# Feed-forward entries with tile 0 multiplied in two parts, old x and y

**Profile.** The page is one execution under the profiler, slowest core; times in us unless marked ns, Lnnn a source line. Parts: engine busy times, 40 slices in busy tenths (PEclk is TensorE's granted clock), DMA queues, the critical chain, the costliest instruction groups (busy, mean ns, idle before and its releaser), DMA issues.

```text
span 2613.9 us, 51649 instructions
## 1 busy us (share of the span) xinstructions
PE 2581.0 (99%) x21931; PEld 2459.9 (94%) x21931; DVE 1529.9 (59%) x1896; ACT 1168.2 (45%) x1576; POOL 302.8 (12%) x305
## 2 busy tenths in 40 slices
PE   8999999999999999999999999999999999999999
PEld 8999988999999986799999999799999999879999
DVE  5556856654655545565465554565456549757554
ACT  5335645443443444443353443343344446545443
POOL 1000015100100145010010000010020000052000
PEclk9999999999999999999999999999999999999999
DMA  6445525454554546444454465364454455235543
GB/s 217 162 144 175 164 70 155 149 168 141 170 170 140 191 136 182 143 152 156 150 177 161 145 189 159 119 181 161 145 178 161 143 180 176 71 116 171 166 142 113
DMA packets 415979, 404.24 MB, mean 155 GB/s; under 512 B 14851, under 2 KB 412015, under 8 KB 415439
## 3 DMA queue, kind: packets, MB, share of 16 engines
q1 hardware_dynamic: 411556, 397.36, 48.4%
q0 software_dynamic: 4096, 4.20, 0.5%
q10 hardware_dynamic: 144, 0.07, 0.0%
HBM read 385.20 MB, written 16.39 MB: 154 GB/s over the span
## 4 chain that ended last, share of the span: by engine, by line
PE 96%; DVE 2%; ACT 1%; issue 1%; DMA 0%; SPq 0%; DVEq 0%; ACTq 0%
PE psum L384 24%; PE psum L385 24%; PE psum L386 23%; PE psum L608 2%; PE psum L612 2%; PE psum L609 2%; PE psum L2933 1%; PE psum L1240 1%; PE psum L2946 1%; PE psum L2971 1%; PE psum L1283 1%; PE psum L479 1%; PE psum L1337 0%; PE psum L1254 0%; PE psum L2131 0%
## 5 line engine op out<-in xcount | busy, mean ns | idle before, releaser
L366 DVE TENSOR_TENSOR w_lo<-raw,w_hi 128x2048 fp32r<-128x2048 f32 (+3 forms) x361 | 743.6, 2060 | 539.8 <-ACT w_hi L349 539.4
L349 ACT ACTIVATE w_hi<-raw 128x2048 fp32r<-128x2048 f32 (+2 forms) x349 | 597.2, 1711 | 822.8 <-PE psum L386 777.2
L384 PE MATMUL psum<-xn_hi,w_hi 128*128 128x288 f32 x3232 | 960.9, 297 | 1.5 <-DVE xn_lo L3237 0.9
L385 PE MATMUL psum<-xn_lo,w_hi 128*128 128x288 f32 x3232 | 953.5, 295 | 0.0
L386 PE MATMUL psum<-xn_hi,w_lo 128*128 128x288 f32 x3232 | 950.3, 294 | 0.0
L384 PEld LDWEIGHTS psum<-xn_hi,w_hi 128*128 128x128 f32 x3232 | 605.5, 187 | 7.1 <-DVE g_cbuf L1691 2.9
L386 PEld LDWEIGHTS psum<-xn_hi,w_lo 128*128 128x128 f32 x3232 | 608.6, 188 | 0.0
L385 PEld LDWEIGHTS psum<-xn_lo,w_hi 128*128 128x128 f32 x3232 | 606.5, 188 | 0.7
L385 PE MATMUL psum<-h_lo,w_hi 128*128 128x288 f32 x1408 | 415.5, 295 | 0.0
L386 PE MATMUL psum<-h_hi,w_lo 128*128 128x288 f32 x1408 | 414.9, 295 | 0.0
L384 PE MATMUL psum<-h_hi,w_hi 128*128 128x288 f32 x1408 | 414.8, 295 | 0.0
(11 more groups left out here) (615 smaller groups left out, 3097.9 us busy)
## 6 DMA issues: line engine op xcount, KB each, us to landing
raw<-w_ffn_up SPq DMA_DIRECT2D x175, 1024.0 KB, 5.1
raw<-w_ffn_down SPq DMA_DIRECT2D x64, 768.0 KB, 4.3
raw<-w_ffn_down SPq DMA_DIRECT2D x64, 640.0 KB, 4.0
raw<-gdn_w_in SPq DMA_DIRECT2D x32, 1024.0 KB, 5.7
raw<-mlstm_w_in SPq DMA_DIRECT2D x12, 1024.0 KB, 5.5
raw<-gdn_w_out SPq DMA_DIRECT2D x8, 1024.0 KB, 5.8
raw<-cache_mla_latent SPq DMA_DIRECT2D x64, 128.0 KB, 2.4
a_split<-cache_mla_latent SPq DMA_DIRECT2D x64, 128.0 KB, 2.4
```

The costliest lines, as they stand in the source:

```text
L349: act.activation(spread(w_hi[slot(u, i)], u), packed(raw[u % NRAW], u), ACT.Copy).then_inc(hi_ready, 1)
L366: dve.tensor_tensor(spread(w_lo[slot(u, i)], u), packed(raw[u % NRAW], u), spread(w_hi[slot(u, i)], u).bitcast(F32), ALU.subtract).then_in ...
L384: pe.matmul(out, wh[:, k, c], hi(k), start=st, stop=False)
L385: pe.matmul(out, wh[:, k, c], lo(k), start=False, stop=False)
```

**Starting point.**

| what | value |
|---|---|
| median of 3 runs | 2619.51 us |
| lowest and highest | 2612.88, 2620.73 us |
| the profiled execution: its own time, its span | 2615.56 us, 2613.9 us |
| TensorE (PE) busy | 2581.0 us, 99% |
| weight loads of TensorE (PEld) busy | 2459.9 us, 94% |
| VectorE (DVE) busy | 1529.9 us, 59% |
| ScalarE (ACT) busy | 1168.2 us, 45% |
| GpSimd (POOL) busy | 302.8 us, 12% |
| chain that ended last | PE 96%, DVE 2%, ACT 1%, issue 1% |
| granted TensorE clock | 0.997 of full speed |

**Task.**

```python
for layer in range(DEPTH):
    ng = norm_gains[layer]
    x = x + 0.5 * _rmsnorm(_swiglu(_rmsnorm(x, ng[0]), w_ffn_up[layer, 0], w_ffn_down[layer, 0]), ng[1])
    h = _rmsnorm(x, ng[2])
    ...
    x = x + _rmsnorm(h, ng[3])
    x = x + 0.5 * _rmsnorm(_swiglu(_rmsnorm(x, ng[4]), w_ffn_up[layer, 1], w_ffn_down[layer, 1]), ng[5])
```

**Change tried.** It acts on the feed-forward sublayers behind the first (of twelve sublayers, counted from 0), those with number 2, 3, 5, 6, 8, 9 or 11 (`led`).

- While sublayer n-1 still runs, ScalarE and VectorE split tile 0 of the old x and of y (with the gain of the coming norm) into four extra tiles (`act_lead`, `dve_lead`).
- In the bubble TensorE multiplies both with tile 0 of the weights (`pe_lead`), instead of the 16 filler matmuls: 24 matmuls. Products of old x start the sums in banks 4 to 7; products of y go to banks 0 to 3.
- The entry then takes tiles 1 to 7 only. ScalarE copies the y products to SBUF, VectorE multiplies them by the factor and adds them to banks 4 to 7, behind the entry (`dve_lead_scaled`, `dve_lead_added`).
- Tile 0's new x is made behind tile 7's, ahead of the split of the third unit on VectorE; its low part comes behind that split. The third unit multiplies tile 0 last in its first half. The squares of tiles 0 and 1 come last.
- The gate and value factors of the first pair read the SBUF sums in place of PSUM.

```diff
--- before.py
+++ after.py
@@ -366,7 +366,7 @@
 
-        def pe_unit(pe, u, outs, hi, lo, start, stop, i=0, ready=None, late=0, leave=None):
+        def pe_unit(pe, u, outs, hi, lo, start, stop, i=0, ready=None, late=0, leave=None, first=0):
 
@@ -377,10 +377,10 @@
                 c = slice(m * P, min((m + 1) * P, n))
-                for k in range(nk):
+                for k in (*range(first, nk), *range(first)):
                     if ready is not None and m == 0:
                         ready(k)
-                    st, sp_ = start and k == 0, stop and k == nk - 1
+                    st, sp_ = start and k == first, stop and k == (first - 1) % nk
                     pe.matmul(out, wh[:, k, c], hi(k), start=st, stop=False)
@@ -416,6 +416,13 @@
         entered = lambda n: sum(cuts(m) for m in range(n))
+        led = lambda n: 0 < n < NSUB and subs[n][0] == "ffn"
+        leads = lambda n: sum(led(m) for m in range(n))
+        parts_at = lambda n: entered(n) + 2 * leads(n)
+        first_tile = lambda n: parts_at(n) + KC + 2
+        term_steps = lambda n: entered(n) - entered(1) + 4 * leads(n)
+        lead_rows = {w_: [at(f"lead{w_}_{q}", [P, T], w_ + T * q, F32R) for q in range(4)] for w_ in (18880, 19488)}
+        lead_of = lambda n: lead_rows[18880 if subs[n - 1][0] == "mlstm" else 19488]
         LAST = NSUB - 1
@@ -431,10 +438,13 @@
             done, chunks = steps_before(q), range(2, H if q % 2 == 0 else H - 1)
-            pool.wait_ge(sq_ready, squares_before(q) + (2 if q % 2 else H))
-            pool.tensor_tensor(sq_part, sq[:, 0:2, :], sq[:, 2:4, :], ALU.add).then_inc(sum_step, 1)
+            first = 1 if q % 2 == 0 and led(q // 2) else 0
+            pool.wait_ge(sq_ready, squares_before(q) + (2 if q % 2 else H - first))
+            pool.tensor_tensor(sq_part, sq[:, 2 * first:2 * first + 2, :], sq[:, 2 * first + 2:2 * first + 4, :], ALU.add
+                               ).then_inc(sum_step, 1)
             for j, i in enumerate(chunks):
                 pool.wait_ge(sq_ready, squares_before(q) + i + 1)
+                i = (i + first) % H
                 pool.wait_ge(sum_step, done + j + 1)
@@ -539,7 +549,93 @@
 
+        def act_lead(act, n):
+
+            if not led(n):
+                return
+            l, g, (x_hi, _, y_hi, _) = subs[n][1], pre_gain(subs[n]), lead_of(n)
+            act.activation(x_hi[:], x[:, 0, :], ACT.Copy, scale=gain(l, g, 0)).then_inc(xhi_ready, 1)
+            act.wait_ge(y_copied, H * (n - 1) + 1)
+            act.activation(y_hi[:], y[:, 0, :], ACT.Copy, scale=gain(l, g, 0)).then_inc(xhi_ready, 1)
+
+        def dve_lead(dve, n):
+
+            if not led(n):
+                return
+            l, g, (x_hi, x_lo, y_hi, y_lo) = subs[n][1], pre_gain(subs[n]), lead_of(n)
+            for i, (src, hi, lo) in enumerate(((x, x_hi, x_lo), (y, y_hi, y_lo))):
+                dve.wait_ge(xhi_ready, parts_at(n) + i + 1)
+                dve.scalar_tensor_tensor(out=lo[:], in0=src[:, 0, :], scalar=gain(l, g, 0), in1=hi[:].bitcast(F32),
+                                         op0=ALU.mult, op1=ALU.subtract).then_inc(xlo_ready, 1)
+
+        def pe_lead(pe, n):
+
+            u0 = ubase[n]
+            pe.wait_ge(lo_ready, u0 + 1)
+            pe.wait_ge(second_lo_ready, n + 1)
+            pe.wait_ge(xlo_ready, parts_at(n) + 2)
+            x_hi, x_lo, y_hi, y_lo = lead_of(n)
+
+            def term(g, m, bank, hi, lo, stop):
+                wh, wl = entry_weights(n, g)
+                pe.matmul(psum[:, bank, 0:T], wh[:, 0, tile(m)], hi[:], start=True, stop=False)
+                pe.matmul(psum[:, bank, 0:T], wh[:, 0, tile(m)], lo[:], start=False, stop=False)
+                return pe.matmul(psum[:, bank, 0:T], wl[:, 0, tile(m)], hi[:], start=False, stop=stop)
+
+            pe.wait_ge(y_copied, H * n - 1)
+            for m in range(2):
+                term(0, m, 4 + m, x_hi, x_lo, False)
+            term(1, 0, 0, y_hi, y_lo, True)
+            for m in range(2):
+                term(0, m, 2 + m, y_hi, y_lo, True)
+            pe.wait_ge(ln_done, 2 * n)
+            term(1, 1, 1, y_hi, y_lo, True).then_inc(first_lo, 1)
+            pe.wait_ge(y_copied, H * n)
+            for m in range(2):
+                term(1, m, 6 + m, x_hi, x_lo, False)
+
+        def act_lead_kept(act, n, g):
+
+            act.wait_ge(first_lo, 2 + leads(n) + 1)
+            act.activation(sg[:, g], psum[:, 2 - 2 * g:4 - 2 * g, 0:T], ACT.Copy).then_inc(first_hi, 1)
+
+        def dve_lead_scaled(dve, n):
+
+            for j, g in enumerate((1, 0)):
+                if g == 0:
+                    dve_low_x(dve, n, 0)
+                dve.wait_ge(first_hi, 2 + 2 * leads(n) + j + 1)
+                dve.tensor_tensor(sg[:, g], sg[:, g], rr[:, 1:2, :].to_broadcast([P, 2, T]), ALU.mult).then_inc(x_term, 1)
+
+        def dve_lead_added(dve, n):
+
+            for j, g in enumerate((1, 0)):
+                dve.wait_ge(x_term, term_steps(n) + KC + j + 1)
+                dve.tensor_tensor(sg[:, g], psum[:, 4 + 2 * g:6 + 2 * g, 0:T], sg[:, g], ALU.add).then_inc(x_term, 1)
+
+        def act_enter_led(act, n):
+
+            l, g = subs[n][1], pre_gain(subs[n])
+            for k in range(1, KC):
+                act.wait_ge(x_ready, entered(n) - entered(1) + k)
+                act.activation(xn_hi[:, k, :], x[:, k, :], ACT.Copy, scale=gain(l, g, k)).then_inc(xhi_ready, 1)
+                if k == 1:
+                    act.activation(eps_t[:, 2:3], eps_t[:, 0:1], ACT.Copy).then_inc(hi_ready, 1)
+                elif k in (2, 4):
+                    act_split_half(act, ubase[n] + 2, k // 2 - 1)
+                elif k == 6:
+                    act_lead_kept(act, n, 1)
+                else:
+                    act_square_x(act, n, k // 2)
+            act_lead_kept(act, n, 0)
+            act.wait_ge(x_ready, entered(n) - entered(1) + KC)
+            act.activation(xn_hi[:, 0, :], x[:, 0, :], ACT.Copy, scale=gain(l, g, 0)).then_inc(xhi_ready, 1)
+            act_square_x(act, n, 0)
+
         def act_enter(act, n):
+            if led(n):
+                act_enter_led(act, n)
+                return
             l, g = subs[n][1], pre_gain(subs[n])
@@ -551,10 +647,12 @@
 
+        x_term = sem("x_term")
+
         def dve_low_x(dve, n, k):
 
             l, g = subs[n][1], pre_gain(subs[n])
-            dve.wait_ge(xhi_ready, entered(n) + k + 1)
+            dve.wait_ge(xhi_ready, first_tile(n) if led(n) and k == 0 else parts_at(n) + led(n) + k + 1)
             dve.scalar_tensor_tensor(out=xn_lo[:, k, :], in0=x[:, k, :], scalar=gain(l, g, k),
@@ -562,10 +660,10 @@
 
-            for i in range(cuts(n) + 1):
+            for i in range(led(n), cuts(n) + 1):
                 if i < cuts(n):
                     chunk(i)
-                if i > 0 and n < NSUB:
+                if i > led(n) and n < NSUB:
                     dve_low_x(dve, n, i - 1)
@@ -597,17 +695,17 @@
             weights = [tuple(entry_weights(n, g)) for g in range(2)]
-            for k in range(KC):
+            for k in range(led(n), KC):
                 if n == 0 and k == 0:
                     pe.wait_ge(first_lo, 1 + outs[0][0])
                 if n == 0 and k == H:
                     pe.wait_ge(*last_half_low)
-                pe.wait_ge(xhi_ready, entered(n) + k + 1)
+                pe.wait_ge(xhi_ready, parts_at(n) + led(n) + k + 1)
                 for g, out, c in outs:
                     hi, lo = weights[g]
                     pe.matmul(out, hi[:, k, c], xn_hi[:, k, :], start=k == 0, stop=False)
                     pe.matmul(out, lo[:, k, c], xn_hi[:, k, :], start=False, stop=False)
-                pe.wait_ge(xlo_ready, entered(n) + k + 1)
+                pe.wait_ge(xlo_ready, parts_at(n) + led(n) + k + 1)
                 for i, (g, out, c) in enumerate(outs):
@@ -640,15 +738,16 @@
             dve.wait_ge(r_ready, 2 * n + 2)
-            t = sem("x_term")
-
-            def chunk(i):
-                w_ = KC // cuts(n + 1)
-                c = slice(w_ * i, w_ * i + w_)
-                dve.tensor_tensor(y[:, c, :], y[:, c, :], rr[:, 1:2, :].to_broadcast([P, w_, T]), ALU.mult).then_inc(t, 1)
-                dve.wait_ge(t, entered(n + 1) - entered(1) + i + 1)
-                dve.tensor_tensor(x[:, c, :], x[:, c, :], y[:, c, :], ALU.add).then_inc(x_ready, 1)
-            dve_enter(dve, n + 1, chunk)
+            dve_enter(dve, n + 1, lambda i: dve_chunk(dve, n + 1, i))
+
+        def dve_chunk(dve, n, i):
+
+            w_ = KC // cuts(n)
+            c = slice(w_ * i, w_ * i + w_)
+            at_step = KC if led(n) and i == 0 else i + 1 - led(n)
+            dve.tensor_tensor(y[:, c, :], y[:, c, :], rr[:, 1:2, :].to_broadcast([P, w_, T]), ALU.mult).then_inc(x_term, 1)
+            dve.wait_ge(x_term, term_steps(n) + at_step)
+            dve.tensor_tensor(x[:, c, :], x[:, c, :], y[:, c, :], ALU.add).then_inc(x_ready, 1)
 
@@ -684,6 +783,10 @@
 
+            def first_ready(k):
```

(42 more changed lines are left out.)

**Effect.** Run time stayed within half a per cent, up by 0.24%.

| | before | after |
|---|---|---|
| median | 2616.98 us (18 runs) | 2624.64 us (18 runs) |
| lowest and highest | 2611.20, 2627.42 us | 2618.41, 2628.57 us |
| ratio after to before | | 1.0024, 95% interval 1.0015 to 1.0032 |
| profiled execution, span | 2613.9 us | 2616.7 us |

By the ratio the change costs 6.3 us, between 3.9 and 8.4. About 10 us less had been forecast.

The account below looks back on a forecast made before the run. TensorE was taken to bound the kernel where the change acts; 1.6 less 0.1 gives 1.5 us per entry, over seven led entries some 10 us, so 2610 us, range 2605 to 2617.

Parts of the forecast that it names:

- The gap: Boundary between sublayers, before the entry: 24 useful matmuls take about 3.2 us in 3.1 us, overrunning by 0.1 us.
- The seven tiles: Feed-forward entry on TensorE: seven tiles instead of eight, 1.6 less 0.1, 1.5 us gained per entry, some 10 us in all.
- The step that failed: VectorE's low split for the third unit, after the entry: expected just in time, 0 to 0.3 us late.
- whether its own result would be in time: GpSimd's sum of squares, ended 2410.95 before its use at 2411.50: expected as tight with tile 0's squares last.
- The way to no gain: Each entry: added VectorE, ScalarE, GpSimd steps make split or sum about 1.5 us late; 2620 or 2622 us; within 0.3% 0.37.

**Why the prediction was wrong.**

**Main cause.** The change was forecast at 2610 us, some 10 us faster, and came out 6.3 us slower by the ratio (2624.64 beside 2616.98 us). GpSimd's sum of squares now starts just ahead of two VectorE steps that TensorE waits for, and whichever engine starts its step second stands until the other is through. Tile 0's addition takes 1.57 us instead of 0.46 and the third unit's low split 3.52 instead of 2.28, so TensorE stands about 2.0 us at the end of each entry that the change acts on. With GpSimd's additions cut to 8 of 288 columns (which leaves out most of the norm's sum) and nothing else changed, both durations and the wait went back (0.46 us, 2.31 us, none), and the kernel took 2611.01 us beside 2618.06.

**The gap** between two sublayers. Forecast: 24 useful matmuls take 3.2 us in a gap of 3.1, and overrun it by 0.1. Measured 3.29 against 3.08 us, an overrun of 0.2. Right to 0.1 us.

**The seven tiles.** Forecast: the entry is shorter by one tile, 1.6 us, net 1.5 per boundary, 10 us in all. TensorE's own part of it was right: with GpSimd out of the way the entry took 11.15 us instead of 12.72, and the boundary (gap, entry and third unit together) 20.84 instead of 22.20, a net gain of 1.36 us, 9.4 us over seven.

**The step that failed.** It is the forecast that the third unit's low split would be "just in time, 0 to 0.3 us late". It ended 1.9 us late: at 2408.24, when TensorE had been through with the entry since about 2406.35. The forecast was made from VectorE's steps alone: 1.4 us in hand before, TensorE 1.5 us earlier, the split earlier by tile 0's low part. As a sum of VectorE's steps that was even cautious: with the 0.51 us of the low part it gives 0.4 us in hand, and with GpSimd cut to 8 columns 0.45 us were measured. What it left out is that the change also moves GpSimd. Before, the sum began when the last two tiles' squares were there, 0.2 us after the split had begun (2401.59 against 2401.40), so the split went through and GpSimd was held back to 3.38 us, at no cost. After, it begins with three squares, while tile 0's update still stands ahead of the split: GpSimd's first addition starts at 2402.92, tile 0's addition at 2403.23 and the split at 2404.72. VectorE comes second both times and loses 2.35 us. GpSimd was looked at in the prediction only for whether its own result would be in time, which it was (2410.80, wanted at 2414.74).

**The way to no gain** that the prediction named, a split late by about 1.5 us in each entry, was the right place. Its size was 2.0 us, its time of 2620 to 2622 us too low, and its cause was given as added steps. The added steps alone do not make the split late: the kernel with the 8-column additions has all of VectorE's and ScalarE's. An earlier start of GpSimd alone does: put into the kernel before, with no other change, it hit tile 7's update, made the same split end 2.35 us later and every one of the seven boundaries 0.95 to 0.98 us longer (one trace).

**Balance.** Gap 0.2 and stall 2.0 us lost against 1.6 us won is 0.6 us lost per boundary, and the traces show 0.63 in all seven: 4.4 us. The medians differ by more, 7.7 us; the ratio's interval, 3.9 to 8.4 us, holds both. Executions of equal mean granted clock differ by 5.5 to 6.8 us. The 1 to 2 us that this leaves outside the seven boundaries were not traced.

**Moving the collision does not remove it.** With GpSimd started after all four squares the split was in time, but the scaling of the y products, tile 0's low part and the fourth unit's split were hit instead; with the split put ahead of tile 0, tile 0's update and then the sum itself, by 1.2 us, were late. Neither kernel could be told from the one before by its time (ratios 1.0000 and 1.0005, each to within 0.0013); by the traces the first gained 0.45 us per boundary and the second lost 0.10. The sum of squares is some 5 us of GpSimd work (three additions of 1.44 us, one of 0.81). Behind the third unit's split VectorE stood idle for 3.76 us before the change; after it, even with GpSimd's additions cut to 8 columns, for 1.00 us, since the scaling of the y products and tile 0's low part now stand there.

**What to carry to other kernels.**

When a change moves a step of one engine, list what else starts on the same signal: here a sum on GpSimd came 1.3 us nearer to the start of the tile work and so ahead of VectorE instead of behind it. A timing margin worked out from durations of before holds only while the neighbours stay in order; where a row of before is already longer than its kind (GpSimd's 3.38 us beside 1.44), it shows a collision that happens to fall on the side that costs nothing. Cutting the suspected neighbour's work to a few columns, with all else in place, settled the question here in one run.

**What the runs showed of the hardware.**

VectorE and GpSimd additions with two SBUF inputs ran one after the other, and whichever started first went through. GpSimd first: an addition from 2402.92 to 2404.48, VectorE's 0.46 us addition issued at 2403.23 ended at 2404.80. VectorE first: a split from 2399.95 to 2402.24, GpSimd's addition issued at 2400.14 took 3.39 us (1.44 alone). The Trainium skill, SBUF — State Buffer, section "SBUF: two separate sides", says that a VectorE instruction with two SBUF inputs and a GpSimd instruction that reads SBUF share a port pair as a lock which the first holds for its whole length while the other blocks; these rows agree. By the same page of the Trainium skill, section "Who interferes with whom", a VectorE instruction with at most one SBUF input, outside the modes in which it takes both port pairs, is not touched. The trace agrees. In the kernel with the split ahead of tile 0's update VectorE adds PSUM to SBUF while GpSimd's last addition runs (it had waited for the split, and ended at 2411.38):

```profile
2410.64 1.42 DVE L614 TENSOR_TENSOR sg<-psum,sg 128x576 f32<-128x576 f32 x2
```

The same two steps took 1.41 us in the changed kernel, where GpSimd was through by then.

The lengths in the records of steps with two SBUF inputs are therefore not their work: the same 2048-column split reads 2.28 us alone, 2.90 and 3.52 us beside GpSimd.
